# Prompt attention with two heads on row halves, values as weights on column halves, and a feature-major gate z

**Profiler page.** One profiled execution on the slowest core, in us unless ns is written; L12 is line 12 of the kernel. 1 busy time (PEld: TensorE's weight loads), 2 busy tenths in 40 slices (PEclk: granted clock), 3 DMA queues, 4 the chain that ended last, 5 costly groups with the idle time before them and its releaser, 6 DMA issues.

```text
span 1751.1 us, 24457 instructions
## 1 busy us (share of the span) xinstructions
PE 1607.4 (92%) x7181; PEld 1067.9 (61%) x7181; DVE 887.6 (51%) x1948; ACT 497.0 (28%) x1081; POOL 209.0 (12%) x354
## 2 busy tenths in 40 slices
PE   4889299999999998999989999997999979999897
PEld 3656166666666666753443366376787847777753
DVE  0699278878878823220440010017777754454325
ACT  0234044443434432120000000023666632333200
POOL 2511111111121200000000000002000023232100
PEclk9999699999999998999989999988999999999879
DMA  9755656676658509211002256103000045554501
GB/s 144 147 89 200 160 84 87 96 105 101 92 95 112 90 5 293 73 49 36 12 7 60 65 152 128 33 3 100 1 1 2 1 147 176 175 183 143 142 36 42
DMA packets 172647, 160.55 MB, mean 92 GB/s; under 512 B 55670, under 2 KB 150265, under 8 KB 172345
## 3 DMA queue, kind: packets, MB, share of 16 engines
q1 hardware_dynamic: 153654, 118.74, 30.2%
q0 software_dynamic: 17024, 34.69, 10.0%
q10 hardware_dynamic: 1864, 5.90, 1.0%
HBM read 152.41 MB, written 16.38 MB: 96 GB/s over the span
## 4 chain that ended last, share of the span: by engine, by line
PE 83%; DVE 5%; SPq 4%; DMA 4%; issue 2%; ACT 1%; POOLq 0%; POOL 0%; DVEq 0%; ACTq 0%
PE bank L1438 19%; PE bank L1510 11%; PE bank L402 9%; PE bank L1792 5%; PE bank L1727 4%; PE bank L1751 4%; PE bank L1626 4%; PE bank L1582 3%; PE bank L1870 3%; PE bank L1599 3%; PE bank L1836 3%; PE bank L1481 3%; DMA arena<-in_cmp_b_dram 2%; PE bank L1741 2%; SPq L484 2%
## 5 line engine op out<-in xcount | busy, mean ns | idle before, releaser
L1438 PE MATMUL bank<-arena 128*128 128x288 f32 x1536 | 404.5, 414 | 23.2 <-DMA arena<-in_conv_w_in_dram 16.6
L1438 PEld LDWEIGHTS bank<-arena 128*128 128x128 f32 x1536 | 287.4, 194 | 94.1 <-issue 12.4
L1108 DVE SCALAR_TENSOR_TENSOR arena<-arena 128x512 f32<-128x512 f32 x464 | 322.8, 763 | 0.0
L1510 PE MATMUL bank<-arena 128*128 128x508 f32 x512 | 238.9, 589 | 0.0
L402 PE MATMUL bank<-arena 128*128 128x512 f32 (+2 forms) x400 | 167.3, 565 | 3.3 <-DVE arena L1185 1.1
L816 ACT COPY arena<-bank 128x512 f32<-128x512 f32 x128 | 74.8, 585 | 288.5 <-PE bank L1481 288.5
L1510 PEld LDWEIGHTS bank<-arena 128*128 128x128 f32 x512 | 97.3, 190 | 74.5 <-issue 61.3
L726 POOL DMA_DIRECT2D arena<-in_cache_kv_dram x136 | 81.4, 599 | 455.8 <-issue 455.8
L402 PEld LDWEIGHTS bank<-arena 128*128 128x128 f32 (+1 forms) x400 | 73.3, 208 | 79.6 <-issue 73.7
L1481 PEld LDWEIGHTS bank<-arena 128*128 128x128 f32 x512 | 64.0, 142 | 90.6 <-issue 56.2
L1481 PE MATMUL bank<-arena 128*128 128x128 f32 x512 | 77.4, 274 | 32.4 <-ACT arena L844 32.4
(11 more groups left out here) (228 smaller groups left out, 1925.8 us busy)
## 6 DMA issues: line engine op xcount, KB each, us to landing
arena<-in_cache_kv_dram POOLq DMA_DIRECT2D x264, 128.0 KB, 4.5
arena<-in_cache_kv_dram SPq DMA_DIRECT2D x248, 128.0 KB, 2.6
arena<-in_conv_w_in_dram SPq DMA_DIRECT2D x48, 512.0 KB, 9.6
arena<-in_nsa_w_in_dram SPq DMA_DIRECT2D x64, 128.0 KB, 2.3
arena<-in_cache_win_dram SPq DMA_DIRECT2D x16, 512.0 KB, 4.6
out_dram<-in_cache_win_dram SPq DMA_DIRECT2D x1, 8064.0 KB
arena<-in_nsa_w_in_dram SPq DMA_DIRECT2D x24, 256.0 KB, 2.6
arena<-in_conv_w_out_dram SPq DMA_DIRECT2D x2, 2048.0 KB, 8.6
```

The costliest lines, as they stand in the source:

```text
L1108: taps.append(ch.mark(dve.scalar_tensor_tensor(part, src, w, part, ALU.mult, ALU.add)))
L1438: last = pe.matmul(bank[pair + h][:, 0:HALF], weights[:, k], xT[:, k, h * HALF:(h + 1) * HALF], start=k == 0, stop=k == KT - 1)
L1510: last = pe.matmul(h, wc[:, s, j, q], x4[:, :, j:j + NC], start=(q == 0 and j == 0), stop=(q == STEPS - 1 and j == 1))
```

**Starting point.**

| | us |
|---|---|
| median of three runs (1753.44 to 1756.29) | 1754.58 |
| profiled execution | 1753.04 |
| its span, first to last instruction | 1751.1 |
| PE busy in the span | 1607.4 (92%) |
| from the end of the key and value products to the first sample scores | 396.5 |
| of it the attention loop | 192.2 |

**Computes.**

```
q, kv, gates, z = nsa_project(x, w_in)          # gates: sigmoid, three per head
kc, vc, ksb, vsb = branch_keys(rows, ...)       # 31 compressed keys; selected blocks
o = gates[0] * softmax(q kc) vc + gates[1] * softmax(q k_sel) v_sel + gates[2] * softmax(q k_win) v_win
y = (o * silu(z)) @ w_out
```

**Patch.** The two heads on the lower and the upper 64 rows of tile m of `qT` form a pair, g2 = 0 and 1: 64 units of (pair m, branch, query tile i). Scores are two products of 64 rows, one on each row half, into two banks. The keys are stored negated, so one DVE operation masks and takes the row minimum, which is the exponential's bias. POOL scales the exponentials by reciprocal and gate before they are transposed. The values are now the PE weights, 64 columns on the column half of their head, and 128 columns of transposed weights stream through them: the output is feature-major and all branches accumulate in one bank per pair. The compressed values join as one product of 31 rows and 512 columns per head. One DVE product with silu(z), now feature-major, gives `oT` (`gated_out`). The branch gates and the key transposes move ahead of the queries, z behind the compressed scores; the compressed softmax runs beside z. SP loads the gates' weights and rows and the compressor's rows before the weights of z. The loop is written out without loop instructions.

The diff, cut to its core:

```diff
+UNITS = [(m, br, i) for m in range(8) for br in range(2) for i in range(TP // P)]
+ROW_BLOCKS = 13
...
                                          w_in[k * P:(k + 1) * P, bass.ds(it * 512 + (base + g * 256), 256)].rearrange(
                                              "p (r d) -> p r d", r=GRP)).then_inc(ring_in[k], 16)
-            load_permuted(0, used + 24)
+            for k in range(KT):
+                sp.wait_ge(ring_used, used + 24 + k + 1)
+                sp.dma_start(ring[:, k, 0:48], w_in[k * P:(k + 1) * P, 2560:2608]).then_inc(ring_in[k], 16)
+            load_permuted(0, used + 32)
...
                                  kv_p[0, 0, :, st_, g].rearrange("(c t) d -> c t d", t=STR)).then_inc(rlp_in, 16)
-            load_permuted(2608, used + 40)
-            for k in range(KT):
-                sp.wait_ge(ring_used, used + 56 + k + 1)
-                sp.dma_start(ring[:, k, 0:48], w_in[k * P:(k + 1) * P, 2560:2608]).then_inc(ring_in[k], 16)
-
             sp.wait_ge(g_ev, TT)
             sp.dma_start(gate_rows, gates[0:64, 4].rearrange("p h j -> p (h j)")).then_inc(gr_out, 16)
             sp.wait_ge(gr_out, 16)
             sp.dma_start(gs, gate_rows.rearrange("(b q) (h j) -> (q h) b j", b=NB, j=3)).then_inc(gr_in, 16)
+            load_permuted(2608, used + 48)
             sp.wait_ge(w2p_ev, 3)
-            sp.wait_ge(vbd_zero, 1)
             for r in range(GRP):
...
-            pe.wait_ge(kv_ev, 20)
-            with pe.Fori(0, 2) as it:
+            for k in range(KT):
+                pe.wait_ge(ring_in[k], 64)
+                token_product(pe, x_tile, k, ring[:, k, 0:48], 48, k == 0, k == KT - 1,
+                              lambda t: pe.wait_ge(kv_ev, 16 + t), g_ps).then_inc(ring_used, 1)
...
+            pe.wait_ge(g_ev, TT)
+            for n in range(4):
+                for t in range(4):
+                    col = (2 + 2 * (n // 2)) * 256 + (n % 2) * P
+                    last = pe.transpose(bank[4 + n][:, t * P:(t + 1) * P], kvr[:, t, col:col + P], ident)
+                last.then_inc(kt_ps, 1)
+
+            def feature_product(it, loaded, free, ready):
                 for k in range(KT):
-                    pe.wait_ge(ring_in[k], it * 32 + 80)
+                    pe.wait_ge(ring_in[k], loaded)
                     for r in range(GRP):
                         if k == 0:
+                                last.then_inc(ready, 1)
+
+            def free_for_queries(r):
+                pe.wait_ge(kt_ev, (1, 1, 2, 3)[r])
+                if r >= 2:
+                    pe.wait_ge(kt_ev_a, r - 1)
+
+            def queries_out(r):
+                pe.wait_ge(q_ev_a, r + 1)
+                pe.wait_ge(q_ev_v, r + 1)
+
+            feature_product(0, 96, free_for_queries, q_ps)
+            feature_product(1, 128, queries_out, q_ps)
+            pe.wait_ge(q_ev_a, 8)
+            pe.wait_ge(q_ev_v, 8)
+
...
-            pe.wait_ge(vbd_in, 64)
-            for i in range(4):
+
+            def free_for_gate(r):
+                if r >= 2:
+                    pe.wait_ge(cs_ev, 2 * r - 2)
+
+            feature_product(0, 160, free_for_gate, zz_ps)
+            feature_product(1, 192, lambda r: pe.wait_ge(zz_ev, r + 1), zz_ps)
+
+            def pair_scores(u):
+                m, br, i = UNITS[u]
+                n = (i + 1) * P
+                if u < 2:
+                    pe.wait_ge(zz_ev, 5 + u)
+                else:
+                    pe.wait_ge(p_ex, 2 * u - 2)
+                for g2 in range(2):
+                    h = slice(g2 * HD, (g2 + 1) * HD)
+                    last = pe.matmul(bank[2 * (u % 2) + g2][:, 0:n], qT[h, m, i * P:(i + 1) * P], ktp[h, br, m // GRP, 0:n],
+                                     start=True, stop=True)
+                last.then_inc(p_sc, 1)
+
...
+
+            def turn_pair(u):
+                i = UNITS[u][2]
+                pe.wait_ge(p_wt, u + 1)
+                if u:
+                    pe.wait_ge(p_te_a, u)
+                    pe.wait_ge(p_te_v, u)
+                else:
+                    pe.wait_ge(zz_ev, 7)
+                for g2 in range(2):
+                    for k in range(i + 1):
+                        last = pe.transpose(bank[4 + g2][:, k * P:(k + 1) * P], prob[:, u % 3, g2, k * P:(k + 1) * P], ident)
+                last.then_inc(p_tp, 1)
+
+            def side_of(m, g2):
+                return bank[6 + m % 2][g2 * HD:(g2 + 1) * HD]
+
+            def values_of(u):
+                m, br, i = UNITS[u]
+                pe.wait_ge(p_te_a, u + 1)
+                pe.wait_ge(p_te_v, u + 1)
+                if br == 0 and i == 0:
+                    if m == 0:
+                        pe.wait_ge(zz_ev, 8)
+                    elif m == 1:
+                        pe.wait_ge(ct_ev, 4)
+                    else:
+                        pe.wait_ge(p_out, m - 1)
+                for k in range(i + 1):
+                    for g2 in range(2):
+                        col = (3 + 2 * br) * 256 + (m // GRP * 2 + g2) * HD
+                        pe.matmul(side_of(m, g2)[:, i * P:(i + 1) * P], kvr[:, k, col:col + HD], probT[u // 4 % 2][:, g2, 3 * k + i],
+                                  start=br == 0 and i == 0, stop=False)
+
+            def compressed_values_of(m):
+                gp, r = divmod(m, GRP)
+                if m == 0:
+                    pe.wait_ge(ct_ev, 4)
+                    pe.wait_ge(vrep_in, 64)
+                rows = slice(32 * r, 32 * r + PCN)
+                for g2 in range(2):
+                    g = gp * 2 + g2
+                    last = pe.matmul(side_of(m, g2), vrep[rows, g * HD:(g + 1) * HD], pcT[rows, g], start=False, stop=True)
+                last.then_inc(p_pv, 1)
+
+            pair_scores(0)
+            pair_scores(1)
+            for u in range(len(UNITS)):
+                if u + 2 < len(UNITS):
+                    pair_scores(u + 2)
+                if u < 4:
+                    turn_compressed(u)
+                turn_pair(u)
+                if u:
+                    values_of(u - 1)
+                    if u % 8 == 0:
+                        compressed_values_of(u // 8 - 1)
+            values_of(len(UNITS) - 1)
+            compressed_values_of(7)
+
+
+            pe.wait_ge(p_out, 8)
 
             def step(b, c, scores=True, output=True):
                 p, s2 = pb[1 - c], 1 - c

...
+            for u, (m, br, i) in enumerate(UNITS):
+                n = (i + 1) * P
+                pool.wait_ge(p_w, u + 1)
                 for g2 in range(2):
+                    part, head = prob[:, u % 3, g2, 0:n], m // GRP * 8 + g2 * GRP + m % GRP
+                    last = pool.tensor_scalar(part, part, ust[:, 2, u % 4, g2:g2 + 1], gates[:, i, head, 1 + br:2 + br], ALU.mult, ALU.mult)
+                last.then_inc(p_wt, 1)
...
+                    act.activation(zT[:, m, 0:HALF], bank[2 * r][:, 0:HALF], ACT.Silu)
+                    act.activation(zT[:, m, HALF:TP], bank[2 * r + 1][:, 0:TP - HALF], ACT.Silu)
+                    act.activation(zts[:, m], bank[2 * r + 1][:, TP - HALF:HALF], ACT.Silu).then_inc(zz_ev, 1)
...
+            for u in range(len(UNITS) + 2):
+                if u >= 2:
+                    v = u - 2
+                    i = UNITS[v][2]
+                    act.wait_ge(p_tp, v + 1)
+                    act.copy(probT[v // 4 % 2][:, 0, i:4 * i + 1:3], bank[4][:, 0:(i + 1) * P].rearrange("p (j n) -> p j n", n=P)
+                             ).then_inc(p_te_a, 1)
+                if u < len(UNITS):
+                    n = (UNITS[u][2] + 1) * P
+                    if u >= 3:
+                        act.wait_ge(p_tp, u - 2)
+                    for g2 in range(2):
+                        act.wait_ge(p_mx, 2 * u + g2 + 1)
+                        act.activation(prob[:, u % 3, g2, 0:n], bank[2 * (u % 2) + g2][:, 0:n], ACT.Exp, scale=-1.0,
+                                       bias=ust[:, 0, u % 4, g2:g2 + 1], accum_out=ust[:, 1, u % 4, g2:g2 + 1]).then_inc(p_ex, 1)
+                if 1 <= u <= 4:
+                    act.wait_ge(ct_ps, u)
+                    act.copy(pcT[:, :, (u - 1) * P:u * P], bank[7][:, :].rearrange("p (g n) -> p g n", g=NKV)).then_inc(ct_ev, 1)
...
+            def row_maxima(u):
+                n = (UNITS[u][2] + 1) * P
+                dve.wait_ge(p_sc, u + 1)
+                for g2 in range(2):
+                    if g2 and u:
+                        reciprocals(u - 1)
+                    s_ = bank[2 * (u % 2) + g2][:, 0:n]
+                    dve.tensor_tensor_reduce(out=s_, in0=s_, in1=posm[:, TP - n:TP], scale=1.0, scalar=BIG, op0=ALU.add, op1=ALU.min,
+                                             accum_out=ust[:, 0, u % 4, g2:g2 + 1]).then_inc(p_mx, 1)
+
+            def reciprocals(u):
+                dve.wait_ge(p_ex, 2 * u + 2)
+                dve.reciprocal(ust[:, 2, u % 4], ust[:, 1, u % 4]).then_inc(p_w, 1)
+
+            def turned_out(u):
+                i = UNITS[u][2]
+                dve.wait_ge(p_tp, u + 1)
```

(19 more changed lines are left out.)

377 lines of the change are left out of this document (96 added, 281 removed).

**Predicted.** PE's own work was taken to bound the loop: 150.4 + 6 + 4 + 3, say 164 us. With the other stages the stretch sums to 334.1 against 396.5, 62.4 less: 1690.6, say 1691 us, range 1663 to 1725.

**After the run.** Change in run time: -3.9%.

The kernel after the change takes 1685.78 us (median of 4 runs, 1683.21 to 1689.43), the kernel before 1755.43 (4 runs, 1753.44 to 1757.48): a ratio of 0.961, 95% interval 0.959 to 0.962. That is 69.7 us less; 1691 was forecast, with a range of 1663 to 1725. The profiled execution took 1683.21 us, span 1681.6, and is the fastest of the four; the profiled execution of before took 1753.04.

A forecast was written before the change was run, and what follows sets the result against it.

The forecast's parts named there:

- Scores on row halves: Attention loop, PE: two 64-row products run concurrently and cost one, 0.213 x (i+1), at least 0.43; 2.35 us per four units.
- Value products at 0.213 per pair: Attention loop, PE: per 128 keys, one 128-column product on each column half, 0.213 us for both heads; 2.13 per four units.
- Changes of shape at 0.18: Loop, PE: each switch between row halves, full array and column halves costs 0.18 us; three per unit, 2.16 per four.
- PE's own round: Attention loop: scores, transposes, values and changes of shape sum to 8.77 us per four units, x 16 = 140.3.
- POOL, 0.56 a piece: Attention loop: each POOL operation scaling the weights, priced as a copy and 0.1, takes 0.56 us in the mean.
- Waits in the steady state: Attention loop: PE's 2.2 us a unit is just longer than the chain's 2.16; 6 us added for units where it isn't.
- clock term: Start of the attention loop: low clock after the gap of filling costs 3 us.
- Branch gates: Branch-gate products of 48 columns keep their 18.3 us at granted clock 0.50 wherever they stand.
- cheap changes of shape: Rival, attention loop: changes of shape cost little, loop 138 us, whole kernel 1665; chance 0.13.
- serial row halves: Rival, loop scores: row halves don't overlap, 31 us more, 1722; chance 0.10, which includes a masked minimum of double cost.
- POOL ends last: Rival, attention loop: POOL's operation takes 1.09 us, a unit 2.69, whole kernel 1716; chance 0.14.
- The clock rival: Rival, attention loop: granted clock falls to 0.50 throughout, 112 us more than forecast, 1803; chance 0.05.

The follow-up runs named there:

- the run on the same rows: Changed kernel with both heads' score products on the lower 64 rows, the second head's scores left out: 1722.4 us.
- the run on one half: Changed kernel with the second branch's value products on the lower column half for both heads: 1700.8 us.
- one more change of shape: Changed kernel with POOL scaling only 8 columns, reciprocals ahead of the minima, and value products between the two heads' transposes: 1697.7 us.
- heads apart: Changed kernel with each head's reciprocal ahead of the minima once its exponential is there, and POOL started per head: 1680.6 us, ratio 0.958.

**Why the prediction was right, and where its terms were off.**

By its own steps, forecast against the trace after:

- **Scores on row halves: right**, by the run on the same rows. Only the narrowest was overpriced: with its change 0.48 us where 0.43 + 0.18 was counted. I had held that four weight loads of 0.107 set a floor; 0.48 less a change of 0.2 is 0.28.
- **Value products at 0.213 per pair: right**, by the records and the run on one half.
- **Changes of shape at 0.18: right.** They measure 0.16 (transposes), 0.17 (values) and 0.2 (scores), some 2.1 us a round and 34 in the loop. The added one cost 0.13 in the transposes alone and 0.21 with the gaps. The rule of the Trainium skill that I cited (TensorEngine Tiling (Array Packing), Key Properties: a change of mode drains the engine) agrees with these. The row that gave the price was a pair of changes in another product.
- **PE's own round:** 8.77 forecast, 8.57 measured.
- **POOL, 0.56 a piece:** 0.61. **Masked minimum:** as the plain reduction.
- **Waits in the steady state: the term that was mis-sized.** I put 6 us on "units where it doesn't", from a chain in means: 2.16 us a unit against PE's 2.2. The round shows 0.94 over PE's own 8.57, 15 us in sixteen rounds. The means hid that units differ in width. It is the 512-key unit's chain that counts, and the work that should cover it is that of the units of 128 and 256 keys. The loop came out at 164.7 for 164 because three other sizes made good for it: PE's own round was 3 us shorter in all, the first fill's only gap was 2.4 us (forecast 4), and the profiled execution had no lower clock (forecast 3).
- **That clock term was real in other executions.** Of the twelve traces with the new order, after and that with one more change of shape show a granted 1.00 throughout the loop's start; the other ten fell behind the loop's first gap, to a mean of 0.57 to 0.70 in the four microseconds behind it. In the trace of heads apart the eight microseconds behind the gap read:

```profile
1180.70:1184.70 4.00, 3.98 (x16) 1.76 (x17) 2.97 (x15) 2.96 (x10) 2.66 (x6) 0.70 1.00 331
1184.70:1188.70 4.00, 4.00 (x36) 3.21 (x34) 2.58 (x12) 3.13 (x9) 1.83 (x3) 0.87 0.24 77
```

  Its first round took 11.44 us where after took 9.95, so the level costs 1.5 us or more. After's profiled execution is also the fastest of its four, by 1.5 to 6 us. Over their whole spans the other three had a mean granted clock of 0.953 to 0.957, and it had 0.960. That they had the low level at this place is likely but has no trace.
- **Branch gates: 18.3 forecast, 15.0 measured.** I held that they ran at the low clock wherever they stand. In both places they begin at the high level and lose it on the way (mean 0.63 before, 0.64 after). Before, PE stood 1.8 us in this stage for VectorE and ScalarE, 1.4 of it in the first three microseconds, at the high level; after it never waits, and 33 records in place of 19 pass in the first four. The key transposes then lie at 0.50 and take 4.1. The queries, with what remained of it (0.98), took 63.9 = 62.4 + 1.5, as forecast.
- **z 62.4: 62.2. Compressor and compressed scores 18.1 + 0.8: 17.9. Tail 1.6: 1.3.** SP's queue cost nothing: no PE wait for DMA stands before the compressor.

The profiled execution came out 7.4 us under the forecast (1683.2 against 1690.6): 5.0 in the stretch (329.1 against the sum of 334.1) and the rest outside it, which the prediction did not cost. Part of that is known: before, PE stood 1.45 us for VectorE between the last token product and the first query product (to 1014.47 in the trace); the branch gates now lie there and the wait is gone. The median of after is 2.6 us above its profiled execution, which is why it lies only 4.8 under the forecast, itself worked out from the profiled execution of before. In the loop itself the agreement (164.7 for 164) is luck in part, as said above.

Of the 69.5 us of the spans, the unrolled kernel before shows 11.5; the tail (7.5), z and the branch gates (9.6) and PE's idle time in the old softmax (8.6) are read from windows, and 2.1 lie outside the stretch. The rest, some 30 us, is the loop with the old softmax window. PE's work there fell by 39 us (172 by the prediction's sum and 14.3 busy in the old softmax window, against 147.6 busy after); the seams and the low clock that unrolling alone left in the old loop are 9 more, and the 17 us in which PE now stands idle in the loop go off again. That split is argued, not tested. The changes of shape, 34 us, take back as much as the overlap of the row halves gives, 2.13 x 16 = 34.

The rivals: cheap changes of shape and serial row halves are excluded. "POOL ends last" was half true: POOL is on the chain that ends the wait, but its 0.61 us is far from the 1.09 that the case needed. The 2.6 cycles per element that I took for it from the Trainium skill (GPSIMD Engine Reference, section 3.1) were misapplied: the section gives them for an operation with two input tensors, and this one reads one; its length rose by 0.84 us per 1000 columns. The clock rival did not come: products of 64 rows with 128 columns held 1.00 in the loop.

**Open:** what is left is 0.50 us a round for VectorE's copy behind two 512-column minima. A version that takes it away and keeps the other chain short (heads apart with the copy between the minima) was not run.

**What to carry to other kernels.**

When units of different size go through a pipeline of several engines, work the chain out for the widest unit against the work that really lies beside it, not in means. A run that shortens one suspect tells whether it was the last wait or only the first of two: look for the next name in PE's waits before you count the gain. Two heads on row halves halved the time of the score products, and two on column halves that of the values; the transposes stayed as they were. Set the changes of shape against that before you build it: at 0.16 to 0.2 us each they took 2.1 of 8.57 us a round here, as much as the row halves gave.

**What the runs showed of the hardware that was not expected.**

- A POOL multiplication by two pointer scalars takes 0.34 us on 128x8 and 0.45, 0.55, 0.66, 0.77 on 128 to 512 columns: some 0.34 us that do not depend on the width, and 0.84 per 1000 columns.
- Score products of 64 rows with 128 columns, four records, went through in 0.48 us with their change of shape; the weight loads set no floor of 0.43. Put behind one another on the same rows they took 0.71.
- The same gap of PE at the loop's start (2.38 us in most traces, 1.94 in the one with serial scores) was followed by the low clock in ten of twelve traces and not in two. In the run with serial scores it stayed at 0.50 for some 17 us and cost about 7.
